# The causal mask of prompt attention: from an identity matmul to a vector add in PSUM

## The chip, the cores and the metric

The kernel runs on one core of a Trainium2 chip. The metric is the device time of one execution in microseconds (us), and the median of the runs shown stands for the kernel. TensorE is called PE below, VectorE DVE, ScalarE ACT, GpSimd POOL and SyncE SP, as the profile does.

## The reference, cut to what matters

The kernel computes one inference step of a decoder trunk with two layers (latent attention, two recurrent head groups, a mixture of experts), for one prompt of 16 + 512 tokens and for eight sample sequences of 8 tokens. The change touches the attention of the prompt alone:

```
s = mla_scores(ql, qr, c, kr)                      # float32, 8 heads, queries in blocks of 128
qpos = i * Q_BLOCK + jnp.arange(Q_BLOCK)
s = jnp.where(kpos[None, :] <= qpos[:, None], s, -jnp.inf)
p = jax.nn.softmax(s, axis=-1)
o = jnp.einsum('bhqk,bkr->bqhr', p, c)
```

With queries in blocks of 128, only the 128 keys of a query block's own position (the diagonal block) need a mask. Key blocks before it are wholly visible, and those behind it are not computed.

## The kernel before, in words

All engines run programs of their own and meet at semaphores. PSUM is used as a ring of eight banks (`group` takes the next one, and waits until the consumer of the bank's content eight groups ago has released it); `full` waits until PE has filled a bank, `rel` releases it.

The prompt attention of each layer is a software pipeline of 17 steps over the list `STEPS` (line 370). Step 0 is a small one for the last 16 prompt positions. Steps 1 to 16 are pairs of heads j = 0 to 3, and in each pair the query blocks i = 3, 0, 2, 1, so four steps make a **group** (one j). A step with block i has W = 128 (i + 1) keys for each of two heads: 512, 128, 384 and 256 in that order. Steps with i = 3 or 2 use two banks (one per head); those with i = 0 or 1 put both heads in one bank (`banks_of`, `place`).

What each engine does in loop round t:

- **PE** (loop at lines 820 to 826): `scores(t)` (line 774 the product of queries and keys, line 775 the mask: a matmul of the identity with the table `causal`, 0 or -1e30, accumulated on the last 128 columns of each head), then `turned(t-2)` (transposes of the normalised weights, recorded under line 461), which waits for DVE's `pq_normed`, then `outputs(t-3)` (line 816), which waits until ACT has copied the transposed weights out of PSUM.
- **DVE** (lines 1780 to 1786): `maxima(t)` (line 1746 for both heads at once where they share a bank, else line 1750 once per head; then line 1752 scales the two maxima, and the signal `pq_max`), `normed(t-1)` (waits for `pq_exp`; line 1766 the reciprocal, line 1769 twice the scaling of the weights; signal `pq_normed`), `outputs(t-3)` (a copy of 128x128 out of PSUM, recorded under line 1403).
- **ACT** (lines 1288 to 1292): `exps(t)` (line 1268, one exponential with sum per head; waits for `pq_max`; signal `pq_exp`), then `turned(t-2)` (the copy of the transposed weights from PSUM, recorded under line 1064).

Each DVE instruction that reads what the one before it wrote has a `drain` between them; `sig` is a drain with a semaphore (line 1399). The scores wait for nothing but the release of their banks and PE's own order. SP loads weights and POOL gathers pages of the sample cache meanwhile; the gathers of the second pair of sequences start when the scores of step 16 are there.

Of the kernel before, what the change touches and what calls it, by code (L numbers as in the profile page):

```python
# [16 lines left out]
ALU = mybir.AluOpType  # L17
# [3 lines left out]
P = 128  # L21
# [35 lines left out]
HD = NOPE + ROPE  # L57
# [88 lines left out]
def build(nc, I, O, at, ncols):  # L146
    with ExitStack() as ctx:
# [14 lines left out]
        def cst(name, rows=P):  # L162
            a, w = at[name]
            return const[0:rows, a:a + w]

        ident, ones, block = cst("ident"), cst("ones"), cst("block")
# [109 lines left out]
        kh = att.get(H, Q0)  # L276
# [40 lines left out]
        qh = zrow[:, 0:H * Q0].rearrange("p (h t) -> p h t", h=H)  # L317
# [79 lines left out]
        def full(eng, key):  # L397

            eng.wait_ge(filled, index[key] + 1)

        def bank(key):
            return ps[:, index[key] % 8, :]
# [27 lines left out]
        def _(pe):  # L430
            mm = nc.tensor.matmul
# [47 lines left out]
            b = group("vec", "A")  # L479
# [16 lines left out]
            for l in range(DEPTH):  # L496
# [12 lines left out]
                b = group(("stin", l), "D")  # L509
                for c in range(2):  # L510
                    i = tr(b[:, c * 32:(c + 1) * 32], srow[0:32, c * P:(c + 1) * P], 32)
# [6 lines left out]
                for h in range(2):  # L518
                    b = group(("small", l, h), "A")
                    for k in range(KD):  # L520
                        i = mm(b[0:SMALL, 0:HALF], wsm[:, k, :], xT[:, k, SH[h]], start=(k == 0), stop=(k == KD - 1))
# [5 lines left out]
                for h in range(2):  # L527
                    b = group(("ga", l, h), "D")
                    done(mm(b[:, 0:HALF], wa[64:64 + GR, :], small[64:64 + GR, SH[h]], start=True, stop=True))
                for j in range(2, EARLY):  # L530
                    project(j, 0)
                    project(j, 1)
                    if j == 4:
                        wait("conv_tails", l + 1)
                        b = group(("tailT", l), "A")
                        for c in range(2):
                            i = tr(b[0:NTAIL, c * P:(c + 1) * P], tail[:, c, 0:NTAIL], P)
# [4 lines left out]
                for qk in range(2):  # L542
                    for j in range(2):
                        for h in range(2):
                            b = group(("mqk", l, qk, j, h), "A")
# [3 lines left out]
                for n, row in enumerate((rowwp, rowe)):  # L549
                    for j in range(2):  # L550
                        for h in range(2):
                            b = group(("spread", l, n, j, h), "A")
# [6 lines left out]
                for c in range(NCH + 1):  # L559
                    smp = c == NCH  # L560
                    n = NS if smp else C
                    cs = slice(c * C, c * C + n)
                    w = 4 * n
                    b = group(("gtok", l, c), "A")
                    for q, src in enumerate((gv[:, 0, cs], gv[:, 1, cs], kt[:, cs])):
                        i = tr(b[0:n, q * P:(q + 1) * P], src, P)
                    done(i)
                    b = group(("vtok", l, c), "A")
                    for q in range(2):
                        i = tr(b[0:n, q * P:(q + 1) * P], mv[:, q, cs], P)  # L570
                    done(i)

                    b = group(("ga_s", l, c), "D")
                    done(mm(b[0:n, 0:w], kt[:, cs], qm[:, :, cs], start=True, stop=True))

                    b = group(("logw", l, c), "A")
# [3 lines left out]
                    b = group(("qk", l, c), "D")  # L580
                    for j in range(2):
                        i = mm(b[0:n, 2 * j * n:2 * (j + 1) * n], mk[:, j, cs], mqm[:, j, :, cs], start=True, stop=True)
                    done(i)
                    b = group(("ktok", l, c), "D")
                    for q in range(2):
                        i = tr(b[0:n, q * P:(q + 1) * P], mk[:, q, cs], P)
# [8 lines left out]
                    b = group(("go", l, c), "A")  # L595
                    for hd in range(GH):
                        r = slice(64 * (hd % 2), 64 * (hd % 2) + 64)
                        o = b[r, (hd // 2) * n:(hd // 2) * n + n]
                        mm(o, gtok[0:n, hd * GV:(hd + 1) * GV], am[0:n, hd * n:(hd + 1) * n], start=True, stop=False)
                        if smp:  # L600
                            for s in range(NSEQ):
                                i = mm(o[:, s * TS:(s + 1) * TS], sgs[:, s, :], qm[:, hd, TP + s * TS:TP + (s + 1) * TS],
                                       start=False, stop=(s == NSEQ - 1))
                        else:
                            i = mm(o, sg[:, :], qm[:, hd, cs], start=False, stop=True)
                    done(i)

                    b = group(("gs", l, c), "D")
                    if smp:
                        for hd in range(GH):  # L610
                            wait("gla_vmask", GH * l + hd + 1)
                            i = mm(b[32 * hd:32 * hd + 32, 0:512], gtok[0:n, 2 * P + GK * hd:2 * P + GK * hd + GK], vm[0:n, hd % 2, :],
                                   start=True, stop=True, tile_position=(0, 32 * hd))
                            if hd < GH - 1:
                                i.then_inc(S("gla_vm_read"), 1)
                    else:
                        for hd in range(GH):
                            i = mm(b[32 * hd:32 * hd + 32, 0:GV], gtok[0:n, 2 * P + GK * hd:2 * P + GK * hd + GK],
                                   gtok[0:n, hd * GV:(hd + 1) * GV], start=True, stop=True, tile_position=(0, 32 * hd))
# [8 lines left out]
                    b = group(("nd", l, c), "A")  # L628
                    for hd in range(MH):
                        r = slice(64 * (hd % 2), 64 * (hd % 2) + 64)  # L630
                        j = hd // 2
                        for x in range(2):
                            o = b[r, (2 * x + j) * n:(2 * x + j + 1) * n]
                            mm(o, vaug[0:n, hd, x * DH:(x + 1) * DH], qkw[0:n, hd * n:(hd + 1) * n], start=True, stop=False)
                            if smp:
                                for s in range(NSEQ):
                                    i = mm(o[:, s * TS:(s + 1) * TS], cns[:, j, s, x * DH:(x + 1) * DH],  # L637
                                           mqw[:, j, hd % 2, TP + s * TS:TP + (s + 1) * TS], start=False, stop=(s == NSEQ - 1))
                            else:
                                i = mm(o, cn[:, j, x * DH:(x + 1) * DH], mqw[:, j, hd % 2, cs], start=False, stop=True)  # L640
# [3 lines left out]
                    if smp:  # L644
                        for j in range(2):
                            b = group(("mu_c", l, j), "D")
                            for a in range(2):
                                hd = 2 * j + a
                                wait("ml_vmask", MH * l + hd + 1)
                                i = mm(b[64 * a:64 * a + 64, 0:512], kws[0:n, hd, :], vm[0:n, hd % 2, :], start=True, stop=True)  # L650
# [3 lines left out]
                            b = group(("mu_n", l, j), "D")  # L654
                            for a in range(2):
                                i = mm(b[64 * a:64 * a + 64, 0:512], kws[0:n, 2 * j + a, :],
                                       cst("seqmask", n).unsqueeze(2).to_broadcast([n, NSEQ, DH]), start=True, stop=True)
                            done(i)
                    else:
                        b = group(("mu", l, c), "D")  # L660
                        for hd in range(MH):
                            i = mm(b[64 * (hd % 2):64 * (hd % 2) + 64, (hd // 2) * P:(hd // 2) * P + P], kws[0:n, hd, :], vaug[0:n, hd, :],
                                   start=True, stop=True)
                        done(i)

                for j in range(2):
                    for h in range(2):
                        wait("gla_sq", l + 1)
                        b = group(("gn", l, j, h), "A")
                        done(mm(b[:, 0:HALF], block, qm[:, j, SH[h]], start=True, stop=True))  # L670
                wait("ml_h", l + 1)
                for j in range(2):
                    for h in range(2):
                        b = group(("mm_", l, j, h), "D")
# [73 lines left out]
                def scores(n):  # L748
                    if n == 0:
                        drained(("qlat", l, 1))  # L750
                        wait("last_q_rotated", l + 1)
                        cs = slice(0, QT)
                        ql = qlat[:, cs, :].rearrange("p t h -> p (t h)")
                        qr = qr0[0:ROPE, cs, :].rearrange("p t h -> p (t h)")
                        b = group(("s", l, n, 0), "A")
                        mm(b, ql, ckv[:, 0:Q0], start=True, stop=False)
                        done(mm(b, qr, kro[0:ROPE, 0:Q0], start=False, stop=True))
                        b = group(("s", l, n, 1), "A")
                        mm(b[:, 0:QT], ql, ckv[:, Q0:TP], start=True, stop=False)
                        mm(b[:, 0:QT], qr, kro[0:ROPE, Q0:TP], start=False, stop=False)  # L760
                        done(mm(b[:, 0:QT], ident, cst("mask_q"), start=False, stop=True))
                        return
                    if n == 1:
                        wait("q_rotated", l + 1)
                        wait("k_spread", l + 1)
                        drained(("q", l, 1))
                        drained(("q", l, 3))
                        drained(("kn", l, 3))
                    j, i_ = STEPS[n]
                    for a in range(2):  # L770
                        x, o = place(n, a)
                        if a == 0 or x == 1:
                            b = group(("s", l, n, x), "A")
                        mm(b[:, o], qh[0:HD, 2 * j + a, i_ * P:(i_ + 1) * P], kh[0:HD, 2 * j + a, 0:(i_ + 1) * P], start=True, stop=False)  # L774
                        i = mm(b[:, o.stop - P:o.stop], ident, cst("causal"), start=False, stop=True)
                        if a == 1 or x < banks_of(n) - 1:
                            done(i)

# [615 lines left out]
        def _(dve):  # L1394
# [72 lines left out]
            for l in range(DEPTH):  # L1467
# [264 lines left out]
                def maxima(n):  # L1732
                    sl = n % NPB
                    if n == 0:
                        for x in range(2):
                            full(dve, ("s", l, n, x))
                            v.tensor_reduce(mxq[:, sl, x:x + 1], bank(("s", l, n, x))[:, 0:Q0 if x == 0 else QT], AX.X, ALU.max)
                        dve.drain()
                        tt(mxq[:, sl, 0:1], mxq[:, sl, 0:1], mxq[:, sl, 1:2], ALU.max)
                        dve.drain()  # L1740
                        ts_(nmq[:, sl, 0:1], mxq[:, sl, 0:1], -SCALE, None, ALU.mult)
                    else:
                        W = P * (STEPS[n][1] + 1)
                        if banks_of(n) == 1:
                            full(dve, ("s", l, n, 0))
                            v.tensor_reduce(mxq[:, sl, :], bank(("s", l, n, 0))[:, 0:2 * W].rearrange("p (a w) -> p a w", a=2), AX.X, ALU.max)
                        else:
                            for a in range(2):
                                full(dve, ("s", l, n, a))
                                v.tensor_reduce(mxq[:, sl, a:a + 1], bank(("s", l, n, a))[:, 0:W], AX.X, ALU.max)  # L1750
                        dve.drain()
                        ts_(nmq[:, sl, :], mxq[:, sl, :], -SCALE, None, ALU.mult)
                    sig("pq_max")
# [601 lines left out]
```

How the kernel before makes its waits and increments, by code:

```python
        def full(eng, key):  # L397
            eng.wait_ge(filled, index[key] + 1)
# [11 lines left out]
        def barrier(eng, name):  # L411
            barriers[name] = barriers.get(name, 0) + 1
            eng.drain().then_inc(S("stage_ended"), 1)
            eng.wait_ge(S("stage_ended"), 5 * barriers[name])
# [18 lines left out]
            def wait(name, v):  # L434
                pe.wait_ge(S(name), v)
# [1 line left out]
            def released(g):  # L437
                c = plan[g]
                v = nth(g)
                if waited.get(c, 0) < v:
                    waited[c] = v
                    pe.wait_ge(rel_sem[c], v)
# [572 lines left out]
                def overflow(k, count):  # L1015
                    with pe.If(count > k):
                        pe.wait_ge(S(f"over_fetched_{l}"), 16 * (k + 1))
                        for c in range(KD):
                            i = tr(ps[:, c // 4, (c % 4) * P:(c % 4 + 1) * P], xg[:, 1, c * P:(c + 1) * P], P)
                        i.then_inc(S(f"over_x_turned_{l}"), 1)
                        pe.wait_ge(S(f"over_x_copied_{l}"), k + 1)
                        pe.wait_ge(S(f"over_weights_{l}"), 48 * (k + 1))
                        for c in range(KD):
                            i = mm(ps[:, 2, :], xgT[:, 0, c, :], wgu[:, 0, c, :], start=(c == 0), stop=(c == KD - 1))
                        i.then_inc(S(f"over_up_{l}"), 1)
                        pe.wait_ge(S(f"over_h_{l}"), k + 1)
                        for f in range(2):
                            i = tr(ps[:, 3, f * P:(f + 1) * P], hh[:, 0, f * P:(f + 1) * P], P)
```

## Time and profile before

| | us |
|---|---|
| median of 3 runs | 1774.3 |
| lowest, highest | 1773.07, 1787.53 |
| the profiled execution's own time | 1783.16 |
| its span, first to last instruction | 1781.4 |
| PE busy, share of the span | 1463.6, 82% |
| DVE busy, share of the span | 693.3, 39% |
| ACT busy, share of the span | 419.1, 24% |

The profiled execution is 8.9 us longer than the median of the runs. All durations come from this one execution. One fp32 matmul of the program shows as two records of PE (and two weight loads); the end of a PE record is modelled, and records of one engine can overlap by a pipeline's depth. The prompt attention of layer 0 lies at 356 to 415 us and that of layer 1 at 1212 to 1271 us.

### The profile page before, as it was taken

To read this page: it belongs to the slowest core of one execution; us is meant where nothing else is said; L and a number is where in the kernel's file an instruction comes from. 1 tells how busy PE (TensorE), PEld (TensorE's weight loads), DVE (VectorE), ACT (ScalarE), POOL (GpSimd) and SP (SyncE) were. 2 spreads that over 40 slices of the span, in tenths; PEclk is the share of its full clock that TensorE was granted. 3 is DMA by queue.
4 is the path that set the end of the run, shared out by engine and by line. 5 is a ranking of instruction groups with operands and counts; after the bars stand their busy time and mean duration, and the time that the engine had idled before them with its cause. 6 is when DMAs were issued, how large, how long until landed. Compare 5 with 4: busy or idle time off the path is not lost.

```text
span 1781.4 us, 19344 instructions
## 1 busy us (share of the span) xinstructions
PE 1463.6 (82%) x7571; PEld 972.8 (55%) x7571; DVE 693.3 (39%) x1333; ACT 419.1 (24%) x883; POOL 124.7 (7%) x157
## 2 busy tenths in 40 slices
PE   2999997798899669999099999779999965999960
PEld 2767665466677534444077676546667763444420
DVE  3542552565412432222544246345641134222217
ACT  2231212454301202212133111135530030212110
POOL 0000000201000010000210000120010001000002
PEclk9999985899899669999599898579999966999975
DMA  8320112202250049997532010220135104899924
GB/s 265 69 53 26 35 31 49 68 1 100 79 189 1 1 161 322 338 340 249 169 65 60 25 36 25 45 70 9 60 119 177 36 1 150 278 330 345 306 101 169
DMA packets 190987, 220.72 MB, mean 124 GB/s; under 512 B 47992, under 2 KB 164168, under 8 KB 188712
## 3 DMA queue, kind: packets, MB, share of 16 engines
q1 hardware_dynamic: 173800, 152.25, 28.4%
q0 software_dynamic: 12336, 49.82, 7.9%
q10 hardware_dynamic: 4752, 17.30, 2.4%
q8 instruction: 65, 1.06, 0.2%
q14 instruction: 34, 0.28, 0.1%
HBM read 187.48 MB, written 31.83 MB: 123 GB/s over the span
## 4 chain that ended last, share of the span: by engine, by line
PE 63%; DMA 13%; DVE 10%; issue 5%; ACT 4%; SPq 2%; DVEq 1%; ACTq 1%; POOL 0%; POOLq 0%; PEldq 0%
PE ps L504 14%; DMA over<-in_moe_w_up 10%; PE ps L983 8%; PE ps L932 7%; PE ps L461 6%; PE ps L999 3%; SPq L2149 2%; PE ps L944 2%; PE ps L774 2%; PE ps L707 2%; PE ps L637 2%; PE ps L892 1%; DMA y_rows<-over 1%; PE ps L816 1%; DVE zT L2014 1%
## 5 line engine op out<-in xcount | busy, mean ns | idle before, releaser
L1064 ACT ACTIVATE over<-ps 128x512 f32<-128x512 f32 (+11 forms) x390 | 186.5, 508 | 514.4 <-PE ps L504 156.5
L504 PE MATMUL ps<-xT,wslot 128*128 128x296 f32 x960 | 255.3, 425 | 0.0
L983 PE MATMUL ps<-over 128*128 128x512 f32 x512 | 233.6, 611 | 23.6 <-DMA over<-in_moe_w_up 21.7
L504 PEld LDWEIGHTS ps<-xT,wslot 128*128 128x128 f32 x960 | 186.2, 197 | 57.7 <-issue 6.3
L461 PE MATMUL ps<-const,over 128*128 128x128 f32 (+4 forms) x988 | 152.7, 288 | 72.6 <-DVEq L414 20.1
L461 PEld LDWEIGHTS ps<-const,over 128*128 128x128 f32 (+4 forms) x988 | 117.7, 144 | 122.8 <-issue 46.0
L983 PEld LDWEIGHTS ps<-over 128*128 128x128 f32 x512 | 97.2, 195 | 140.1 <-issue 113.2
L932 PE MATMUL ps<-mix,wslot 128*128 128x296 f32 x512 | 128.1, 413 | 1.6 <-PEq L414 1.6
L1974 DVE TENSOR_SCALAR over<-over 128x256 f32<-128x256 f32 x33 | 9.7, 294 | 289.6 <-ACT over L1346 263.2
L999 PE MATMUL ps<-over 128*128 128x512 f32 x256 | 115.3, 594 | 1.2 <-DVE over L1403 1.2
L932 PEld LDWEIGHTS ps<-mix,wslot 128*128 128x128 f32 x512 | 97.4, 190 | 32.0 <-PEq L414 2.2
L1403 DVE COPY over<-ps 128x512 f32<-128x512 f32 (+4 forms) x132 | 68.2, 526 | 117.7 <-PE ps L504 66.1
L461 PE MATMUL ps<-const,zT 128*128 128x128 f32 x192 | 32.6, 330 | 51.1 <-ACTq L1097 47.5
L2114 POOL DMA_INDIRECT over<-x_rows,fetch x32 | 30.3, 946 | 625.9 <-DVEq L1399 347.7
L999 PEld LDWEIGHTS ps<-over 128*128 128x128 f32 x256 | 46.4, 191 | 48.4 <-issue 48.4
L1346 ACT ACTIVATE over<-ps 128x256 f32<-128x256 f32 x32 | 12.3, 384 | 249.1 <-PE ps L983 249.1
L1833 DVE SCALAR_TENSOR_TENSOR zT<-xT,ps 128x296 f32<-128x296 f32 x32 | 14.8, 463 | 114.8 <-PE ps L932 114.8
L1976 DVE RECIPROCAL over<-over 128x256 f32<-128x256 f32 x33 | 57.8, 1753 | 2.4
L461 PEld LDWEIGHTS ps<-const,zT 128*128 128x128 f32 x192 | 27.3, 174 | 53.9 <-issue 42.6
L944 PE MATMUL ps<-routerw,xT 128*128 128x16 f32 (+1 forms) x160 | 31.9, 359 | 22.5 <-ACTq L1079 22.5
L774 PE MATMUL ps<-over,zT 96*128 96x512 f32 (+3 forms) x128 | 47.9, 456 | 0.0
L1071 ACT ACTIVATE xT<-zT 128x2368 f32<-128x2368 f32 x4 | 8.7, 2176 | 164.4 <-DVEq L1399 164.4
(374 smaller groups left out, 1915.2 us busy)
## 6 DMA issues: line engine op xcount, KB each, us to landing
over<-in_moe_w_gate SPq DMA_DIRECT2D x33, 1024.0 KB, 9.8
over<-in_moe_w_up SPq DMA_DIRECT2D x33, 1024.0 KB, 12.2
over<-in_moe_w_down SPq DMA_DIRECT2D x33, 1024.0 KB, 6.0
y_rows<-over ACTq DMA_DIRECT2D x33, 512.0 KB, 7.2
wslot<-in_w_in SPq DMA_DIRECT2D x30, 512.0 KB, 4.0
wslot<-in_w_out SPq DMA_DIRECT2D x16, 512.0 KB, 3.8
y_rows<-over SPq DMA_DIRECT2D x1, 4608.0 KB, 13.5
x_rows<-zT SPq DMA_DIRECT2D x2, 2048.0 KB, 6.8
```

The lines of the kernel that those rows point to most:

```text
L461: return nc.tensor.transpose(out, in_, ident[0:n, 0:n])
L504: i = mm(b[:, 0:HALF], wslot[:, u % NSLOT, k, :], xT[:, k, SH[h]], start=(k == 0), stop=(k == KD - 1))
L637: i = mm(o[:, s * TS:(s + 1) * TS], cns[:, j, s, x * DH:(x + 1) * DH], mqw[:, j, hd % 2, TP + s * TS:TP + (s + 1) * TS], start=False, stop ...
L707: i = mm(b, wuq[:, k, m * P:(m + 1) * P], cq[:, k, 0:Q0], start=(k == 0), stop=(k == 1))
L774: mm(b[:, o], qh[0:HD, 2 * j + a, i_ * P:(i_ + 1) * P], kh[0:HD, 2 * j + a, 0:(i_ + 1) * P], start=True, stop=False)
L932: i = mm(b[:, 0:HALF], wslot[:, u % NSLOT, k, :], mix[:, k, SH[h]], start=(k == 0), stop=(k == KD - 1))
L944: i = mm(b[0:r, t * E:(t + 1) * E], xT[:, k, t * P:t * P + r], routerw[:, k, :], start=(k == 0), stop=(k == KD - 1))
L983: i = mm(b, xgT[:, e % 2, k, :], wgu[:, e % 2, k, :], start=(k == 0), stop=(k == KD - 1))
L999: i = mm(b, hT[:, e % 2, f, :], wdn[:, e % 2, f, x * 512:(x + 1) * 512], start=(f == 0), stop=(f == 1))
L1064: rel(f_(dst, src, ACT.Copy), key, "A")
L1403: rel(v.tensor_copy(dst, src), key, "D")
L1976: v.reciprocal(e_h, e_h)
```

## The change

In the program of PE the matmul of the identity with the mask table is gone, and the product of queries and keys is now a whole accumulation group of its own. In the program of DVE, `maxima` adds the table to the diagonal block in PSUM, in place, before it reduces: where the two heads share a bank as one `tensor_tensor` of 128x256 (the table broadcast over the heads), else as one of 128x128 per head. A `drain` stands between the adds and the reductions. Where there are two banks, both adds now come before the first reduction, and so the wait for the second head's bank does too. Step 0 is unchanged.

```diff
@@ PE, scores(n)
-                        mm(b[:, o], qh[0:HD, 2 * j + a, i_ * P:(i_ + 1) * P], kh[0:HD, 2 * j + a, 0:(i_ + 1) * P], start=True, stop=False)
-                        i = mm(b[:, o.stop - P:o.stop], ident, cst("causal"), start=False, stop=True)
+                        i = mm(b[:, o], qh[0:HD, 2 * j + a, i_ * P:(i_ + 1) * P], kh[0:HD, 2 * j + a, 0:(i_ + 1) * P], start=True, stop=True)
@@ DVE, maxima(n)
                         if banks_of(n) == 1:
                             full(dve, ("s", l, n, 0))
+                            d = bank(("s", l, n, 0))[:, 0:2 * W].rearrange("p (a w) -> p a w", a=2)[:, :, W - P:W]
+                            tt(d, d, cst("causal").unsqueeze(1).to_broadcast([P, 2, P]), ALU.add)
+                            dve.drain()
                             v.tensor_reduce(mxq[:, sl, :], bank(("s", l, n, 0))[:, 0:2 * W].rearrange("p (a w) -> p a w", a=2), AX.X, ALU.max)
                         else:
                             for a in range(2):
                                 full(dve, ("s", l, n, a))
+                                d = bank(("s", l, n, a))[:, W - P:W]
+                                tt(d, d, cst("causal"), ALU.add)
+                            dve.drain()
+                            for a in range(2):
                                 v.tensor_reduce(mxq[:, sl, a:a + 1], bank(("s", l, n, a))[:, 0:W], AX.X, ALU.max)
                         dve.drain()
                         ts_(nmq[:, sl, :], mxq[:, sl, :], -SCALE, None, ALU.mult)
```

## Rows read from the trace of the kernel before

**Rows 1.** The page, part 1: engine, busy us, share of the span, instructions.

```profile
PE 1463.6 (82%) x7571; PEld 972.8 (55%) x7571; DVE 693.3 (39%) x1333; ACT 419.1 (24%) x883; POOL 124.7 (7%) x157
```

**Rows 2.** The page, part 4: shares of the chain that ended last, by engine.

```profile
PE 63%; DMA 13%; DVE 10%; issue 5%; ACT 4%; SPq 2%; DVEq 1%; ACTq 1%; POOL 0%; POOLq 0%; PEldq 0%
```

**Rows 3.** Stretches: start:end, length, busy us (instructions) by engine, PE clock, DMA.

```profile
371.00:384.30 13.30, 12.16 (x95) 8.96 (x93) 9.01 (x28) 7.66 (x25) 0.00 (x0) 1.00 0.00 0
...
397.60:415.30 17.70, 15.46 (x129) 11.33 (x128) 11.11 (x34) 9.71 (x29) 3.78 (x4) 1.00 0.21 70
```

**Rows 4.** Groups of instructions by shape, 356 to 415: busy us, mean ns, idle before.

```profile
L775 PE MATMUL ps<-const 128*128 128x128 f32 x64 | 12.4, 274 | 0.0
```

**Rows 5.** Chain of waits, layer 0: start us, us, what held the chain.

```profile
370.00 1.03 PE ps L816 x16
371.04 1.06 PE ps L774 x2
...
373.18 0.22 PE ps L775 x2
...
374.44 0.68 ACT over L1268
...
376.97 0.88 PE ps L816 x12
377.86 0.84 PE ps L774 x2
...
379.57 0.22 PE ps L775 x2
...
380.69 0.58 ACT over L1268
...
383.23 1.10 PE ps L816 x16
```

**Rows 6.** Timeline of DVE, first step of the second group: start, length, idle before.

```profile
372.35 0.69 DVE L1750 TENSOR_REDUCE over<-ps 128x1 f32<-128x512 f32 x1
373.43 0.69 DVE L1750 TENSOR_REDUCE over<-ps 128x1 f32<-128x512 f32 x1 [0.39 <-PE ps L775]
374.20 0.17 DVE L1752 TENSOR_SCALAR over<-over 128x2 f32<-128x2 f32 x1
```

**Rows 7.** Groups of DVE instructions by shape, 290 to 1180: busy us, mean ns.

```profile
L1980 DVE TENSOR_TENSOR over<-ps,over 128x256 f32<-128x256 f32 x16 | 6.8, 425 | 1.2
...
L1403 DVE COPY mix<-ps 128x128 f32<-128x128 f32 x16 | 4.7, 292 | 4.0 <-PE ps L816 2.9
...
L1657 DVE SCALAR_TENSOR_TENSOR over<-over,ps 128x128 f32<-128x128 f32 x8 | 2.8, 348 | 17.7 <-PE ps L662 17.2
...
L1650 DVE TENSOR_TENSOR over<-over,ps 128x64 f32<-128x64 f32 x8 | 1.8, 220 | 0.9 <-PE ps L618 0.5
```

**Rows 8.** Timeline of DVE, then of ACT, in the first group (steps 1 to 4).

```profile
364.65 0.88 DVE L1769 TENSOR_SCALAR over<-over 128x512 f32<-128x512 f32 x2
365.65 1.04 DVE L1750 TENSOR_REDUCE over<-ps 128x1 f32<-128x384 f32 x2
...
368.35 1.08 ACT L1064 ACTIVATE over<-ps 128x512 f32<-128x512 f32 x2
```

**Rows 9.** Chain of waits, last group of layer 0 (steps 13 to 16).

```profile
397.64 1.05 PE ps L774 x2
...
409.69 0.69 DVE over L1746
...
412.05 0.88 PE ps L461 x6
```

**Rows 10.** Waits of 371 to 384.4: engine line, released by, us, times, longest.

```profile
ACT over L1268 <- PE ps L461: 2.3, 1, 2.3
```

**Rows 11.** Stretches of the sample attention behind it, columns as in rows 3.

```profile
444.00:446.50 2.50, 1.48 (x13) 1.29 (x12) 1.38 (x5) 1.73 (x5) 0.00 (x0) 0.94 1.04 423
446.50:450.00 3.50, 3.50 (x19) 3.33 (x18) 1.73 (x4) 2.39 (x8) 0.00 (x0) 0.55 0.29 115
```

## The prediction

> **What bounds the kernel now.** The page first: PE is busy 82% of the span, DVE 39% [rows 1], and of the chain that ended last 63% runs through PE and 10% through DVE [rows 2]. Read alone, this says that moving work from PE to DVE pays. It is an average over stages, so the attention stage has to be read by itself. There, one group of four steps takes 13.3 us, with PE busy 12.16 us and DVE 9.01 [rows 3]. PE is at 91%, not at 100%, and DVE at 68%: something else closes the loop.
>
> The chain of waits through the second group shows what [rows 5]. PE computes the scores of the step with 512 keys from 371.04 to 373.18 + 0.22 = 373.40. ACT begins its exponentials at 374.44. PE's `outputs` begins at 376.97, behind ACT's copy, then PE goes straight into the scores of the step with 384 keys (377.86, ended at 379.57 + 0.22 = 379.79); ACT at 380.69; PE's `outputs` at 383.23, which ends at 384.33 and opens the next group. So the loop is: PE scores, DVE maxima, ACT exponentials and copy, PE outputs, PE scores, twice in a group. The steps with i = 0 and 1 run beside it. From the end of the scores to ACT there are 1.03 us (373.40 to 374.43 or so) for 512 keys and 0.90 us (379.79 to 380.69) for 384. The timeline of DVE shows why so little: the first head's reduction (372.35) runs while PE computes the second head, so just one reduction of 0.69 us, the scaling of 0.17 us and three hand-overs of 0.03 to 0.08 us lie behind PE [rows 6].
>
> The waits put ACT's idle time down to PE [rows 10]. I read that otherwise: in the code `exps` waits for `pq_max`, and DVE's scaling ends at 374.20 + 0.17 = 374.37, some 0.07 us before ACT starts [rows 5, 6].
>
> **What the change removes.** 64 mask matmuls of the program, 32 a layer, which are 64 records a layer [rows 4]. Each lengthens the chain by 0.22 us [rows 5]; the 274 ns of a record [rows 4] is latency, not cost. In a group of four steps there are 8 of them: 4 on the loop (the steps with 512 and 384 keys), 0.88 us; the other 4 end in front of a wait for ACT, and save nothing as long as that wait is there. If all 64 counted, the change would save 14.1 us.
>
> **What it adds.** DVE gets 24 adds a layer: 16 of 128x128 and 8 of 128x256. No row has a DVE instruction that writes PSUM. The nearest with a source in PSUM: a `tensor_tensor` of 128x256 takes 425 ns, a copy of 128x128 takes 292; the ends for 128x128 are 220 (128x64) and 348 (128x128 of three operands) [rows 7]. I take 0.29 and 0.42 us, because the copy has the shape and the 425 ns has the operation. The added drain: two reductions of 128x384 with nothing between them take 1.04 us, 0.56 each, an overlap of 0.08 [rows 8]; with a drain the next starts 0.08 us after the end (373.43 + 0.69 = 374.12, then 374.20) [rows 6]. So a drain between instructions that could overlap costs 0.16 us. A PSUM write may settle more slowly; for that I allow up to one more 0.29 us.
>
> The larger cost is the order. Both adds and the drain now come before the first reduction, so the first head's reduction, hidden before, lies behind PE's last score.
>
> For 512 keys, from the end of the scores: hand-over 0.03, add 0.29, drain 0.08, two reductions 0.69 + 0.69 - 0.08 = 1.30, gap 0.08, scaling 0.17, hand-over 0.06: 2.01 us, against 1.03. That is +0.98. For 384 keys: 0.03 + 0.29 + 0.08 + 1.04 + 0.08 + 0.17 + 0.06 = 1.75, against 0.90: +0.85. The group: +0.98 + 0.85 - 0.88 = **+0.95 us**, so 14.25 in place of 13.3.
>
> Does the cover for the small steps hold? They get 0.42 + 0.08 = 0.50 us each on DVE. DVE's work in a group rises from 9.01 to 9.01 + 4 x 0.29 + 2 x 0.42 = 11.0 us, and to about 12.6 with its some 14 hand-overs of 0.1 each and the new drains: under 14.25. What queues behind the longer `maxima` on DVE is `normed` and the copy of the outputs; in steady state `normed` of the 512-key step would end about 5.8 us after that step's scores, and PE asks for it after about 6.9. So it stays hidden, and if the adds cost twice as much (+2.0 us a group) that cover is gone.
>
> The first group is another case. DVE goes from `normed` (364.65 to 365.53) into the two reductions (365.65) without a wait [rows 8], so there DVE is the bound, and all that is added before ACT's third exponential is late: 0.54 (512 keys, 0.98 less two masks), 0.50 (128 keys), 0.58 for the two adds and drain of 384: 1.6 us. ACT's copy ended at 368.35 + 1.08 = 369.43 and PE began the outputs that need it at 370.00 [rows 5, 8]: 0.57 us of slack, less 1.6, gives **+1.1 us**. The last group ends otherwise: the 512-key step gives +0.98 - 0.44, the masks of the 384-key step -0.44, and behind it the chain goes through DVE's reduction of the 256-key step (409.69), `normed` and PE's transposes at 412.05 [rows 9]. There 0.50 us is added, 0.44 of masks is saved, and DVE itself arrives some 0.3 us late from the longer 384-key step: together **+0.5**.
>
> Sum of a layer: 1.1 + 2 x 0.95 + 0.5 = 3.5 us; two layers +7.0 us. What follows (the page gathers, the sample attention, the projection) starts from the end of this stage, and shifts whole. Against the profiled execution's own time, 1783.16, that is 1790.2; the median of the runs shown is 8.9 us lower, so the forecast is 1774.3 + 7.0 = **1781.3 us**.
>
> **The bounds.** Low: 0.22 for an add and no price for the drain gives +0.50 a group, some +4 in all. High: 0.35 for an add and 0.29 more for a settling PSUM write give +1.65 a group, some +12. So 1778 to 1787 for this case by itself. A rule on the drain would take the sum lower. By the Trainium skill (VectorE: DVE Perf Modes, The DRAIN you can't avoid) each DVE instruction waits for the pipeline to empty anyway and a semaphore costs nothing extra; the drains would then be free, 16 on the path of two layers at 0.16 us are 2.5 us, and the sum would be +4.5. The trace disagrees for the two reductions of 1.04 us, which overlap [rows 8], and I keep the row.
>
> **The rivals.** *Faster (0.07).* The waits are right as they stand: ACT waits for PE's sequence, not for DVE [rows 10]. Then DVE's additions vanish in that wait and PE's shorter sequence is what counts: 64 x 0.22 us off, 1774.3 - 14.1 = 1760. For it: the attribution and the chain, which goes from PE's outputs to ACT. Against: the signal in the code, and the 0.07 us. It decides if DVE's maxima end more than 1 us before ACT starts.
>
> *DVE becomes the bound (0.12).* In-place adds on PSUM cost 0.6 and 0.85 us, or the drain behind them does; then DVE needs 14.6 us and more a group, and late `normed` holds PE's transposes. With +1.3 to 2.3 us a group over 7.4 groups' worth of loop (the four groups of each layer, the last counted by its short path): +10 to +17, so 1784 to 1791.
>
> *The clock falls (0.11).* PE now idles longer: about 4 of 14.25 us in a group, where it was 1.1 of 13.3 [rows 3]. All of the attention ran at 1.00 of 2.4 GHz. Later, after a stretch with PE busy 1.48 of 2.5 us, mostly transposes and 16-column matmuls, the granted clock was 0.55 over 446.5 to 450, so mostly at 1.2 GHz [rows 11]. On the loop PE works 5.4 us a group (scores 1.92 and 1.49, outputs 0.88 and 1.10, without masks); at the lower level in half of each group that is +2.7, over eight groups some +22: 1774.3 + 7 + 22 = 1803. It passes 1% with four such halves in all. The Trainium skill (TensorE: Matmul & The Clock Gate, Part 4: PE-mode transpose) says that transposes don't count as busy PE in the same way, which speaks for this rival; the row behind 444 agrees.
>
> *No effect that counts (0.06).* The mask's matmuls cost more than 0.22 us on the loop (a drained array, a weight load that no longer hides), and saving and price cancel: 1774.
>
> The forecast itself keeps 0.64.
>
> **The numbers.** The range takes the forecast's 1778 to 1787, the DVE rival up to 1791 and the neutral case: 1773 to 1792. The faster rival and the clock rival are outside, 0.18. About 1% (17.7 us) is what a measurement of this kernel can tell from no change, its three runs lie 0.8% apart. Faster by over 1% would need more than all the masks, 0.02. Slower by over 1% (over 1792) needs the clock rival or the far end of the DVE rival: 0.12. The rest, 0.86, is within 1%.
>
> **What the changed profile would show.** No L775 matmuls with the table, 24 `tensor_tensor` a layer of 0.29 and 0.42 us with PSUM on both sides. In the second group 2.0 us from the last score to ACT's first exponential where 1.03 stood, both reductions behind the adds, ACT idle some 1 us longer each time; a period of 14.2 us; PE busy about 10.4 of it at clock 1.00. The attention stages 3.5 us longer each, the others unchanged. I am wrong if the period falls below 13.3, if the adds are longer than 0.5 us, or if PE's clock in these stretches is below 1.00.

## The result: slower, and by more than was forecast

The changed kernel took 1797.62 us (median of 10 runs, 1791.9 to 1807.97). The kernel before, over 10 runs, had a median of 1779.2 us (1770.3 to 1789.99), 4.9 us above that of the three runs shown ahead of the prediction. The ratio is 1.0104, 95% interval 1.0070 to 1.0137: 12 to 24 us slower. The forecast of 1781.3 us and its upper end of 1792 were both too low, and +7.0 us was under half of the 18.4 us between the two medians. Compared twice more with the kernel before, the change gave 1.0091 (1.0059 to 1.0122) and 1.0062 (1.0038 to 1.0086).

The page of the kernel after, its head and part 1:

```profile
span 1793.3 us, 19168 instructions
...
PE 1456.0 (81%) x7443; PEld 959.0 (53%) x7443; DVE 707.4 (39%) x1381; ACT 419.5 (23%) x883; POOL 124.3 (7%) x157
```

PE has 128 matmul records fewer and DVE 48 instructions more, against [rows 1]. The chain of waits through the second group answers to [rows 5] (columns: start us, us, what held the chain):

```profile
371.36 1.93 PE ps L774 x4
373.28 0.02 issue
373.31 0.30 DVE ps L1753
...
373.68 0.69 DVE over L1756
374.37 0.60 DVEq L1757
...
375.05 0.17 DVE over L1758
...
375.28 0.69 ACT over L1267
...
377.82 0.88 PE ps L815 x12
378.70 1.50 PE ps L774 x4
380.20 0.02 issue
380.23 0.30 DVE ps L1753
...
384.48 1.10 PE ps L815 x16
385.58 1.93 PE ps L774 x4
```

The mask is gone from PE's stretches (1.93 us for two heads of 512 keys, 1.50 for 384), and in its place stand an add, a drain and both reductions: from the last score at 373.29 to ACT's first exponential at 375.28 there are 1.99 us, where 1.03 stood. In 371 to 385.6 the wait is now attributed as I had read it (us in all, times, longest):

```profile
ACT over L1267 <- DVEq L1398: 6.2, 3, 2.9
```

The adds themselves, by shape (busy us, mean ns), answer to [rows 7]:

```profile
L1753 DVE TENSOR_TENSOR ps<-ps,const 128x128 f32<-128x128 f32 x16 | 4.8, 299 | 7.7 <-PE ps L774 7.5
...
L1746 DVE TENSOR_TENSOR ps<-ps,const 128x256 f32<-128x256 f32 x8 | 3.4, 426 | 1.6 <-PE ps L774 1.5
```

What was not forecast shows in the stretches of the four groups of layer 0, which answer to [rows 3] (start:end, length, busy us by engine, granted clock of PE as a share of 2.4 GHz, DMA):

```profile
357.29:371.29 14.00, 10.65 (x60) 7.26 (x59) 9.72 (x31) 6.75 (x22) 0.00 (x0) 0.88 0.01 2
371.29:385.51 14.22, 10.67 (x79) 6.96 (x77) 11.12 (x34) 8.01 (x26) 0.00 (x0) 1.00 0.00 0
385.51:399.73 14.22, 10.68 (x79) 6.96 (x77) 10.21 (x33) 7.43 (x23) 0.00 (x0) 1.00 0.00 1
399.73:420.62 20.89, 16.92 (x113) 11.35 (x112) 12.66 (x40) 9.24 (x27) 3.77 (x4) 0.84 0.20 66
```

and in the same stretches of the kernel before:

```profile
359.02:370.96 11.94, 10.69 (x75) 8.31 (x74) 7.60 (x24) 6.48 (x21) 0.00 (x0) 1.00 0.01 2
370.96:384.27 13.31, 12.17 (x95) 8.97 (x93) 9.02 (x28) 7.67 (x25) 0.00 (x0) 1.00 0.00 0
...
397.57:415.29 17.72, 15.48 (x129) 11.35 (x128) 11.14 (x34) 9.74 (x30) 3.78 (x4) 1.00 0.21 69
```

The two steady groups are 0.91 us longer, as forecast (+0.95). But in the first and the last group the granted clock, TensorE's share of 2.4 GHz in that stretch, was below 1.00. Finer stretches of the kernel after show the level and what PE did before:

```profile
359.30:362.40 3.10, 0.43 (x5) 0.24 (x3) 2.56 (x7) 1.14 (x3) 0.00 (x0) 1.00 0.00 0
362.40:366.00 3.60, 3.60 (x10) 2.16 (x11) 2.37 (x7) 1.86 (x8) 0.00 (x0) 0.54 0.01 2
...
401.00:408.00 7.00, 4.50 (x33) 3.00 (x32) 5.29 (x16) 3.62 (x11) 0.00 (x0) 0.93 0.00 1
408.00:412.00 4.00, 4.00 (x12) 2.51 (x11) 1.62 (x4) 0.00 (x0) 0.00 (x0) 0.50 0.00 0
```

PE worked 0.43 of 3.10 us and then ran the next 3.6 us mostly at 1.2 GHz (0.54). In 401 to 408 it worked 4.50 of 7.00 us, with waits of 1.33 and 1.16 us, and then ran 4 us at 0.50. The timeline of PE shows the wait ahead of the first fall, and the one at the same place in the kernel before:

```profile
362.37 1.10 PE L461 MATMUL ps<-const,over 128*128 128x128 f32 x5 [2.67 <-DVEq L1398]
```

```profile
363.58 0.77 PE L461 MATMUL ps<-const,over 128*128 128x128 f32 x5 [1.25 <-DVEq L1399]
```

The whole attention stage, from the first scores of step 1 to the last output, took 63.3 us in layer 0 and 64.4 in layer 1, where it had been 56.3 and 56.0: +15.4 us in this execution.

### The profile page after: what moved, and what is told of

The parts are those of the page before. It is cut to its first block, busy times and chain, and to the rows that moved or that the text cites. A ratio compares the mean times of both kernels' runs of the same rounds, so it can differ in the third digit from the quotient of the medians.

```text
span 1793.3 us, 19168 instructions
## 1 busy us (share of the span) xinstructions
PE 1456.0 (81%) x7443; PEld 959.0 (53%) x7443; DVE 707.4 (39%) x1381; ACT 419.5 (23%) x883; POOL 124.3 (7%) x157
## 3 DMA queue, kind: packets, MB, share of 16 engines
q8 instruction: 63, 1.03, 0.2%
## 4 chain that ended last, share of the span: by engine, by line
PE 62%; DMA 13%; DVE 10%; issue 6%; ACT 4%; SPq 2%; DVEq 2%; POOL 1%; ACTq 1%; POOLq 0%; PEldq 0%
PE ps L504 14%; DMA over<-in_moe_w_up 9%; PE ps L982 7%; PE ps L931 7%; PE ps L461 5%; PE ps L998 3%; SPq L2155 2%; PE ps L774 2%; PE ps L943 2%; PE ps L707 2%; PE ps L637 2%; DMA y_rows<-over 1%; PE ps L891 1%; PE ps L815 1%; DVE zT L2020 1%
## 5 line engine op out<-in xcount | busy, mean ns | idle before, releaser
L461 PEld LDWEIGHTS ps<-const,over 128*128 128x128 f32 (+4 forms) x988 | 122.0, 147 | 145.3 <-issue 53.4
L1982 DVE RECIPROCAL over<-over 128x256 f32<-128x256 f32 x33 | 57.8, 1753 | 2.4
L1267 ACT ACTIVATE over<-ps,over 128x512 f32<-128x512 f32 (+3 forms) x68 | 35.1, 522 | 61.1 <-DVEq L1398 51.8
## 6 DMA issues: line engine op xcount, KB each, us to landing
over<-in_moe_w_up SPq DMA_DIRECT2D x33, 1024.0 KB, 12.2
```

The source lines that it names most:

```text
L461: return nc.tensor.transpose(out, in_, ident[0:n, 0:n])
L1982: v.reciprocal(e_h, e_h)
```

## The experiments

Theory A: the loop got longer by the amount forecast, because the first reduction is no longer hidden; and PE, which now waits longer, loses its clock in parts of both stages. The rivals, one by one: the extra is chance; DVE's writes to PSUM and the drain are the cost; PE's missing work, not its waiting, brings the clock down. Each kernel was run beside the kernel before on one chip. "Stage" is from the first scores of step 1 to the last output of step 16, for both layers; 56.3 and 56.0 us in the kernel before.

**The change itself, and the kernel before against itself.** Neither kernel is edited.

> The changed kernel again, as the yardstick of this chip. Theory A (the loop got longer and PE's idle time let its clock fall): steady groups of 14.22 us with no fall, and again some half-groups with the clock below 1.00, attention stages +6 to +9 us each against before, +13 to +20 us in all. Theory B (the falls of the first profile were chance): both stages +3.5 to +4 us, +7 us in all.

> The change once more. If the falls of the clock are systematic: first groups of both stages below 1.00 a third time, stages +6 to +9 us each against before, ratio 1.008 to 1.011. If what lies outside the stages adds to it systematically, the stretches behind them are longer than in the kernel before of this call.

> The kernel before against itself: what the comparison shows where nothing changed. Ratio 1.000 with an interval of about 0.25% either way; clock 1.00 in both attention stages, 13.3 us a group, stages of 56.0 to 56.3 us. If the stretches behind the stages (experts) differ from the first profile by 3 us or more, differences of that size elsewhere are no effect of a change.

Measured: ratios 1.0091 and 1.0062 as above; stages 64.1 and 61.8 us, then 63.3 and 61.8 us. The falls repeat: in three traces of the change the first group of each layer had a clock of 0.88 in six of six, and 14 of 24 groups in all were below 1.00, where none of 16 was in two traces of the kernel before. So they are no chance. In layer 1 the wait in the first group is longer, 3.02 us in place of 2.67. The kernel before against itself gave 0.9979 (0.9955 to 1.0004), stages of 56.3 and 56.0 us again; 0.2%, some 4 us, can come from nothing, and the stretch of layer 0's experts alone took 251.0 us in one of its traces and 257.2 in the other.

What a group costs behind a fall, and at 1.00, stands side by side in the third and fourth group of layer 1 in the third trace of the change:

```profile
1247.09:1262.61 15.52, 12.25 (x78) 7.89 (x76) 10.45 (x33) 7.24 (x22) 0.00 (x0) 0.89 0.01 2
1262.61:1280.35 17.74, 14.00 (x113) 9.36 (x112) 12.49 (x39) 9.54 (x28) 3.86 (x4) 1.00 0.24 84
```

The third group with a fall takes 15.52 us against 14.22, +1.3; the last group of layer 1 takes 17.74 without a fall against 20.28 with one (in the first trace of the change), +2.5, and against 17.44 in the kernel before: +0.3, where +0.5 was forecast. The 20.89 us above are layer 0's last group, which is 0.28 us longer than layer 1's in the kernel before as well.

**PE's waits filled.** PE multiplies the identity by a constant table into a bank that it will use next, where it would wait:

```diff
+                def fill(w, ahead=0):
+                    g = len(plan) + ahead
+                    released(g - 8)
+                    mm(ps[:, g % 8, 0:w], ident, const[:, 0:w], start=True, stop=True)
...
                 def turned(n):
+                    if n == 0:
+                        fill(512)
+                        fill(512)
+                    elif STEPS[n][1] == 1:
+                        fill(512)
                     wait("pq_normed", len(STEPS) * l + n + 1)
...
                 def outputs(n):
+                    if n and STEPS[n][1] >= 2:
+                        fill(256)
                     drained(("pt", l, n, banks_of(n) - 1))
```

> As the change, but PE multiplies identity by a constant table into a free bank where it would idle (512 columns before the transposes of each 256-key step, 256 columns before the outputs of the steps with 512 and 384 keys, twice 512 before the transposes of step 0); the results are overwritten. Theory A: clock 1.00 through both stages, groups still 14.2 us (the filling fits into idle time), each stage +3.5 to +4.5 us against before, +7 to +9 in all, some 8 us faster than the change. Rival (the falls don't come from PE's idle time): falls as in the change and +15 to +25 us.

> The change with PE's idle time filled, again. Clock 1.00 and groups of 14.2 us again if the filling is what holds the clock; stages +4.7 us each against before, total +9 to +11 us (1.005 to 1.006), against 1.009 to 1.010 for the change.

The four groups of layer 0 in the first of the two traces:

```profile
356.48:369.90 13.42, 11.33 (x66) 7.20 (x65) 9.68 (x31) 6.79 (x22) 0.00 (x0) 1.00 0.01 2
369.90:384.12 14.22, 12.41 (x85) 7.73 (x83) 11.07 (x34) 7.95 (x26) 0.00 (x0) 1.00 0.00 0
384.12:398.33 14.21, 12.40 (x85) 7.72 (x83) 10.22 (x33) 7.42 (x23) 0.00 (x0) 1.00 0.00 1
398.33:417.51 19.18, 16.90 (x123) 10.79 (x122) 12.62 (x40) 9.24 (x27) 3.84 (x4) 1.00 0.30 104
```

All 16 groups of the two traces have a clock of 1.00 and the steady ones stay at 14.2 us. The fillings shorten PE's waits and add work to PE at once; with the kernel that has both masks, below, which adds work without removing the waits and falls all the same, this points to PE's waiting. The stages of layer 0 took 61.0 and 61.1 us in the two traces, those of layer 1 60.8 in both. Layer 1's last group took 18.91 us, 1.2 longer than 17.74: there fillings stand on the path to the last outputs, a flaw of this experiment and no cost of the change.

In all, the ratios were 1.0073 (1.0044 to 1.0103) and 1.0104 (1.0070 to 1.0138). I had expected a total some 8 us below the change's, then 1.005 to 1.006, and that did not come: these stages are 4.4 us shorter than the change's, and the timed runs neither show nor exclude a gain of that size. In the two traces the stretch behind layer 1's stage was 515.7 and 519.1 us long, against 507.8 to 511.5 in the three of the change and 510.2 and 510.3 before. Why it is longer there no run settles. So the gain of the clock is shown for the stages, not for the whole kernel.

**The order undone.** Each head's add is followed by its own drain and reduction:

```diff
                                 tt(d, d, cst("causal"), ALU.add)
-                            dve.drain()
-                            for a in range(2):
+                                dve.drain()
                                 v.tensor_reduce(mxq[:, sl, a:a + 1], bank(("s", l, n, a))[:, 0:W], AX.X, ALU.max)
```

> As the change, but each head's add is followed by its drain and its reduction before the second head's bank is waited for, so the first reduction hides behind PE again. Theory A: from the last score to ACT 0.03+0.29+0.08+0.69+0.08+0.17+0.06=1.40 us for 512 keys (2.01 in the change) and 1.27 for 384, a group of 13.3-0.88+0.37+0.37=13.16 us, fewer falls of the clock, -1 to +6 us against before. Rival (the adds in PSUM and the drain are the cost, the order is not): group stays above 14 us, +13 to +18 us.

> The per-head order without filling, once more. If its falls (clock 0.78 to 0.89 in seven of eight groups) are systematic: the same again, stages near 64 us, although a group takes 13.5 us at clock 1.00. If they were chance: groups of 13.2 to 13.5 us and ratio 1.001 to 1.003.

> The per-head order of adds and reductions, and the fillings of PE's idle time, together. If the clock is why the per-head order alone gave groups of 15 to 16 us: clock 1.00 in both stages, steady groups of 13.2 to 13.3 us, stages within 1 us of the kernel before, so 0 to +3 us in all. Rival (the per-head order is slow for another reason, such as DVE's longer sequence): groups above 14 us though the clock is 1.00.

Alone, this order was no faster than the change, against what I had expected (-1 to +6 us, fewer falls): 1.0084 (1.0050 to 1.0119) and 1.0085 (1.0051 to 1.0118), stages of 62.6 to 64.4 us. With the fillings it gave 1.0015 (0.9993 to 1.0036), stages of 58.4 and 57.8 us. Two steady groups without the fillings (second trace), then two with them:

```profile
374.97:390.76 15.79, 13.60 (x79) 9.16 (x77) 10.59 (x32) 7.43 (x22) 0.00 (x0) 0.78 0.00 0
390.76:405.67 14.91, 12.14 (x79) 8.06 (x77) 10.99 (x35) 7.62 (x23) 0.00 (x0) 0.89 0.01 2
```

```profile
367.90:381.36 13.46, 12.21 (x84) 7.72 (x82) 10.89 (x34) 7.78 (x24) 0.00 (x0) 1.00 0.00 0
381.36:394.83 13.47, 12.21 (x85) 7.72 (x83) 10.56 (x33) 7.45 (x23) 0.00 (x0) 1.00 0.01 2
```

At a clock of 1.00 the order brings the group from 14.22 to 13.47 us, so the hidden reduction is worth 0.75 us a group. I had expected 13.16; the timeline of DVE in the kernel with both edits shows the rest:

```profile
369.06 0.30 DVE L1765 TENSOR_TENSOR ps<-ps,const 128x128 f32<-128x128 f32 x1 [0.33 <-PE ps L774]
369.44 0.69 DVE L1767 TENSOR_REDUCE over<-ps 128x1 f32<-128x512 f32 x1
370.05 0.29 DVE L1765 TENSOR_TENSOR ps<-ps,const 128x128 f32<-128x128 f32 x1
```

The first head's add and reduction together outlast PE's 0.86 us for the second head, so the second add comes about 0.2 us late. Why the clock falls in every one of the 16 groups of the two traces without fillings (0.78 to 0.91), oftener than in the change, although PE waits less there, no run settles.

**One part of the change alone.** First the masks of the small steps (128 and 256 keys) on DVE, those of the others on PE; then the reverse.

The first edit, against the change; DVE's adds and drain for the steps with 512 and 384 keys are taken out as well, which is not shown:

```diff
+                        big = i_ >= 2
-                        i = mm(b[:, o], ..., start=True, stop=True)
+                        i = mm(b[:, o], ..., start=True, stop=not big)
+                        if big:
+                            i = mm(b[:, o.stop - P:o.stop], ident, cst("causal"), start=False, stop=True)
```

> Only the steps with 128 and 256 keys get their mask from DVE, the others from PE as before. The loop theory: these steps are off the loop, 8 adds a layer of 0.42 us and 0.88 us less PE work a group change nothing in steady groups (13.3 us); +0.0 to +0.5 us at the ends of a stage. If all masks on PE counted: 12.4 us.

> Only the steps with 512 and 384 keys get their mask from DVE, in the change's order. The loop theory: all of the steady cost is here, 14.22 us a group as in the change. The clock should fall about as often as there or a little less, since PE keeps four of eight masks. Rival (the small steps bring part of the cost): 13.6 to 13.9 us.

A steady group of each, small steps first:

```profile
370.86:384.17 13.31, 11.36 (x87) 8.03 (x85) 10.05 (x32) 7.84 (x24) 0.00 (x0) 1.00 0.00 0
```

```profile
371.14:385.36 14.22, 11.35 (x87) 7.98 (x85) 10.37 (x32) 7.81 (x27) 0.00 (x0) 1.00 0.00 0
```

The loop theory holds to the hundredth wherever the clock was 1.00: 13.31 us with the small steps' masks moved, as in the kernel before; 14.22 with the others moved, as in the change. Yet the first kernel was slower too, 1.0030 (1.0000 to 1.0059), where I had expected half a microsecond a stage: its stages took 59.0 and 58.7 us, because the clock fell to 0.87 in the first groups and to 0.89 in one more of each layer. The second gave 1.0071 (1.0044 to 1.0097), stages of 62.2 and 63.2 us.

**Both masks, and none.** The first kernel keeps PE's mask matmuls beside DVE's adds; the second has neither.

Both: PE as before, DVE as in the change. None: PE as in the change, DVE as before; this leaves the causal mask out.

> DVE as in the change, but PE keeps its mask matmuls too (the mask is added twice). The loop theory: the group gets DVE's part alone, 13.3+0.98+0.85=15.1 us. On the clock: if what PE lost in work matters, it stays nearer 1.00 than in the change; if the idle time in one piece matters, it falls as there. Stages +7 to +8 us each without falls, more with. Rival (the first profile's extra is noise): total below the change.

> No mask at all, neither PE's matmul nor DVE's add; the order of DVE is that of before. This leaves the causal mask out. The loop theory: 13.3-0.88=12.42 us a group, each stage -3.2 to -3.7 us at clock 1.00. If all masks counted: 13.3-1.76=11.54 us. If PE's smaller share of work alone brings the clock down: falls and a smaller gain.

> No mask on any engine, again, with more rounds; the causal mask is left out. Both stages were 4 us shorter each. If what follows starts from their end: -8 us in all (ratio 0.9955). If something behind them takes a gain back: no difference, 0.998 to 1.003, and the trace shows the stretches behind the stages longer by 3 us each.

With both, the ratio was 1.0145 (1.0094 to 1.0196). Its one trace is of an execution of 1827 us, where the other five took 1798 to 1810, so it is read for the clock alone: below 1.00 in all eight groups, 0.80 and 0.90 in two middle ones.

```profile
373.38:390.53 17.15, 15.37 (x94) 11.01 (x92) 10.37 (x31) 7.41 (x22) 0.00 (x0) 0.80 0.00 0
390.53:407.27 16.74, 13.87 (x94) 9.86 (x92) 11.11 (x36) 8.22 (x25) 0.00 (x0) 0.90 0.00 1
```

Here PE has all the work that it had before, and the clock falls. The other five executions fit that: the ratio stands for 17 to 35 us, where 14 to 16 were expected without falls. Without any mask PE has as little work as in the change, and the clock was 1.00 in 14 of 16 groups. So missing work alone is not the cause. No group of the first kernel ran at 1.00, and the expected 15.1 us could not be read. The second gave its group as expected:

```profile
370.38:382.79 12.41, 10.46 (x79) 7.04 (x77) 9.30 (x28) 7.88 (x26) 0.00 (x0) 1.00 0.00 0
```

12.41 us for 12.42: four of eight masks count. Three of its four stages were 4.0 us shorter than before, the fourth 1.2. But its totals were 1.0003 (0.9974 to 1.0032) and 1.0009 (0.9984 to 1.0034). A gain of 8 us would be 0.9955, outside both intervals; at least some 2 or 3 us of what the stages save do not reach the end. In the two traces the stretch between the stages was no longer than before (797.8 and 798.4 us, against 799.9 and 803.5), and the one behind layer 1's stage was: 514.1 and 518.5 us, against 510.2 and 510.3. The output of the attention differs in this kernel, and so does what the experts are fed, so I can't say whether that stretch takes the gain back or other data do. That stays open.

**The mask ahead of the scores.** The mask matmul of the next step goes into its bank before PE waits for ACT, and the scores accumulate onto it. The edit is against the kernel before, whose two matmuls it replaces.

```diff
+                        i = mm(b[:, o.stop - P:o.stop], q_, k_[:, i_ * P:(i_ + 1) * P], start=False, stop=last and i_ == 0)
+                        if i_:
+                            i = mm(b[:, o.start:o.stop - P], q_, k_[:, 0:i_ * P], start=False, stop=last)
...
+                        mm(d, ident, cst("causal").unsqueeze(1).to_broadcast([P, 2 // nb, P]), start=True, stop=False)
...
+                    if step + 1 < len(STEPS):
+                        mask_ahead(step + 1, 1 if step >= 3 else 0)
                     if step >= 3:
                         outputs(step - 3)
```

> As the kernel before, but the mask matmul (identity times table) of the next step goes first into its bank, before PE waits for ACT's copy, and the product of queries and keys accumulates onto it, the diagonal columns by a matmul of their own; DVE as before. Theory A: the 0.44 us of masks on the loop in the steps with 512 and 384 keys go into PE's wait, the group is 13.3-0.88=12.4 us or up to 0.4 more for the split products, -4 to -7 us against before. Rival (the loop isn't set by PE's scores): group stays at 13.3 us, no difference.

> The mask matmul issued ahead, again, with more rounds; stages were 2.3 us shorter each. If the stage's gain reaches the end: ratio 0.997 to 0.998. Else 1.000.

```profile
372.41:385.00 12.59, 12.15 (x102) 9.64 (x101) 8.77 (x27) 7.34 (x23) 0.00 (x0) 1.00 0.00 1
```

The group is 12.59 us, 0.7 below the kernel before, and the stages are 2.3 us shorter each. In all: 0.9990 (0.9966 to 1.0014) and 1.0005 (0.9985 to 1.0025). It beats the change by about 1%, and ties with the kernel before as far as these runs can tell, where I had expected 4 to 7 us less; 4.6 us reaching the end would be 0.9974, outside the second interval.

**The first group over all traces.** The longest wait of PE in the first group of a stage and the fall there go together. With at most 1.31 us (the kernel before, the mask ahead, both kernels with fillings) no fall in 14 stages; with 1.70 us (no mask, and the small steps' masks moved) a fall in 3 of 6; with 2.18 us or more (the other kernels) in 14 of 14. That one kernel, without a mask, falls in one stage of four at the same 1.70 us shows that the wait does not decide it alone. The later groups have no such order: they fell behind waits of about 1.4 us and less in some traces and did not in others.

## Why the prediction was wrong, point by point

**What bounds the stage: right.** The loop through PE, DVE, ACT and PE sets it, and ACT waited for DVE, whatever the waits of the kernel before named. The two kernels with part of DVE's adds and the one without a mask gave 13.31, 14.22 and 12.41 us a group, for 13.3, 14.22 and 12.42 expected.

**The prices: right.** 0.30 and 0.43 us for the adds, for 0.29 and 0.42. A write to PSUM settles no more slowly: the reduction starts at 373.68, 0.07 us behind the add's end. 1.99 us for 2.01 from the last score to ACT. PE's busy time in the second group was 10.67 us, for about 10.4. The rule that I weighed (the Trainium skill, VectorE: DVE Perf Modes, The DRAIN you can't avoid), by which the drains would be free, does not fit this trace either: two reductions of 128x384 with no drain between them overlap, 1.02 us for the two at 0.55 us each. The same section says that a next instruction which is not held starts earlier, so it leaves room for such a pair.

**The steady groups and the ends: right as far as they can be read at a full clock.** +0.91 for +0.95 a group; the last group +0.3 for +0.5 (17.74 against 17.44). The first group was never seen at 1.00 without fillings; with them it took 13.42 us, so its loss is at most +1.5, for +1.1; the forecast's term of 0.58 us for two adds and a drain there holds the two adds of 0.29 alone. Together a layer loses at most 1.5 + 0.9 + 0.9 + 0.3 = 3.6 us at a full clock, two layers 7.2, for the forecast's 7.0. That these agree so well is partly luck: one end was priced too low and the other too high.

**The step that failed: PE's clock.** The sum took it as 1.00 throughout. The rival "the clock falls" named the mechanism, with a chance of 0.11, and its size was off the other way: I priced half of each group, +22 us, where 4 or 5 of 8 groups fell, for some 0.6 to 1.0 us in a first group, 1.1 to 1.3 in a third and 2.5 to 2.9 in a last one. The stages of the three traces of the change were 15.4, 13.7 and 12.9 us longer than the kernel before's, 14.0 on average; less 7.2 that is some 6.8 us for the clock, about half of what the stages lost. It is the term that the sum put at nothing. I had counted PE's idle time (about 4 of 14.25 us) and seen the row behind which the clock dropped [rows 11]; what I missed is that the first group's new wait had no match in the attention of the kernel before, where the longest one was 1.25 us, under half of its 2.67, and a case without a match should have carried far more than 0.11. The fillings show it in the stages: the same kernel, with PE kept busy, ran at 1.00 in 16 of 16 groups. Why the later groups fall in one trace and not in another stays open. The rival that DVE becomes the bound, and the one that masks cost more, did not come true.

**The rest.** The stages account for 14.0 us; the three ratios of the change, on 1781 us, mean 18.5, 16.2 and 11.0, on average 15.2. The difference of 1.2 us is within the 4 us that the kernel before showed against itself. The median that the forecast started from was 4.9 us low as well, most of the 5.6 us by which 1797.62 lies above 1792; moved up by 4.9 us the upper end, 1796.9, would still have been missed by 0.7.

## What to carry to other kernels

Before work is moved off TensorE in a stage that ends in hand-overs, walk the loop from the trace: only work on the loop is saved, and a two-part producer whose first part was consumed under its second (here a reduction under the second head's scores) must keep its order. Then look at the longest wait that the move leaves on TensorE: where it has no match in the old trace of that stage, the sum at a full clock is only a lower bound, and a version with that wait filled tells the two apart within the stage. Check the total by itself: savings of 4 to 8 us in these stages did not show in it.

## What the runs showed of the hardware

The kernel before, with PE busy 12.2 of 13.3 us in its steady groups, kept 2.4 GHz in 16 of 16 groups of its attention. The change, with PE idle in the first group for 2.67 us (layer 0) or 3.02 us (layer 1) in one piece, had 0.88 there in six of six. With the masks of the small steps alone moved, PE was busy 11.36 of 13.31 us in a steady group and still fell to 0.89 in the next in one layer. Matmuls into a bank that is overwritten later, placed where PE waits anyway, held the clock at 1.00 and cost nothing in the steady groups (14.22 us with and without them); on the path to the last outputs they cost time (18.91 for 17.74 us in layer 1). A `tensor_tensor` in place on PSUM took 299 ns for 128x128, where a copy out of PSUM takes 292, and 426 ns for 128x256, where one that reads PSUM and writes elsewhere takes 425 [rows 7]. No run here separates transposes from other matmuls in what they do for the clock.
